# Input norm's scale and shift moved to the copies of hT, loads reordered, and matmuls on zeros at the start, in a hybrid decoder layer

## The chip, the cores and the metric

The kernel runs on one core of one Trainium2 chip. The metric is the device time of one launch in microseconds (us). Before the change three runs gave 636.04, 637.04 and 637.18 us, so a median of 637.04 us.

## The reference

One layer of a decoder trunk over 256 tokens of 1024 channels, all in fp32. What matters here is its beginning:

```python
h = layer_norm(x, ln_in_g, ln_in_b)          # (x - mean) * rsqrt(var + eps) * g + b
for l in range(DEPTH):                       # DEPTH = 1
    proj = h @ w_in[l] + b_in[l]
    (conv_in, r_q, r_f, r_i, r_g, a_q, a_c, i_q, i_k, i_w, gate_in) = jnp.split(proj, split_points, axis=-1)
    ...                                      # conv module, gated recurrence, sparse attention
    h = layer_norm(DEEPNORM_ALPHA * h + merged @ w_out[l], ln_mix_g[l], ln_mix_b[l])
    ...                                      # 32 experts, top 4, and one shared expert; last layer norm
```

So the normalised h is used twice: transposed, as an operand of every product with `w_in`, and much later as it is, in the residual sum.

## The kernel before, in words

The 256 tokens are two blocks of 128 (`TB = 2`). `h` holds them token-major (128 partitions x 2 x 1024); `hT` holds the transpose, channels on the partitions, 8 pieces of 128 channels by 256 tokens. The program is written out by hand, one instruction list for each engine, and semaphores tie the lists together; nothing is reordered by a scheduler.

At the start VectorE (DVE) takes block 0 and then block 1 through `layer_norm` (L730): two `bn_stats`, `bn_aggr`, a small `tensor_scalar` that asks GpSimd (POOL) for a power of -0.5 (L442), then `(h - mean) * gain` (L741) and `* rstd + bias` (L745) over 1024 columns. The gain and bias, broadcast over 128 partitions, are loaded by ScalarE's queue ahead of block 1 of x and the constants (L514 to L516).

TensorE (PE) first waits for all small parameters and the constants (L1161 to L1163), transposes the parameter rows and makes the table of position biases (L1164 to L1167), and then transposes h, 8 pieces for each block, into PSUM (`transpose_h`, L1143). ScalarE (ACT) and VectorE copy the pieces out of PSUM to `hT` (L509, L511, L753).

From there PE works in "turns" numbered t, which use PSUM bank t % 2 in alternation; `s_turn` counts those done and `s_free` those whose bank is read out. Turn 0 is the token-major product for the latent c and the indexer's weights (`tokm`, L1157); turn 1 the indexer's q (`feat`, L1149); turn 2 its k (L1185); turns 3 to 6 the conv input (c = 0 to 3), turns 7 to 10 the attention q, 11 and 12 the forget gate, and so on. After turn 6 VectorE picks the top keys of block 1 and starts on the conv taps (L837); it joins the attention logits at L852.

Weights come through SyncE's (SP's) queue in items of 1.8 to 2 MB into a ring of six slots; item 0 serves turns 0 to 2, items 1 and 2 turns 3 to 6. Item n from the seventh on is issued when the turn that frees its slot is done. The first six are not held back, but for one wait, that the row-bias loads of GpSimd's queue have landed, ahead of item 1 (L386). In the last half of the kernel 16 pairs of experts follow one another, and their weights are issued as slots come free (L409 to L414).

Of the kernel before, what the change touches and what calls it, by code (L numbers as in the profile page):

```python
# [68 lines left out]
def build(nc, x, ln_in_g, ln_in_b, w_in, b_in, conv_dw, conv_b, conv_ln_g, conv_ln_b, w_conv_proj,  # L69
# [7 lines left out]
    with ctx:  # L77
# [286 lines left out]
        def _(sp):  # L364
            sp.dma_start(h[:, 0, :], x[0, 0:P, :]).then_inc(s_x[0], 16)

# [17 lines left out]
            for n, (src, k, w) in enumerate(stream):  # L384
                if n == 1:
# [9 lines left out]
                dst = slot(n, k, w)  # L395
                if n == 0:
                    dst = dst[:, :, NH_I:N_IDX_COLS]
                sp.dma_start(dst, src).then_inc(s_w[n % WSLOTS], 16)
# [98 lines left out]
        def _(act):  # L497
# [28 lines left out]
            act.wait_ge(s_lbv, 1)
            nc.scalar.activation(lb, lb, ACT.Exp).then_inc(s_lba, 1)
            act.wait_ge(s_lbv, 2)
            nc.scalar.activation(lb_a, lb_a, ACT.Ln)
            link(nc.scalar.activation(lb_ln, lb, ACT.Ln, bias=1.0, scale=-1.0))  # L530
            act.sem_inc(s_lba, 1)
# [172 lines left out]
        def _(dve):  # L704
# [51 lines left out]
            dve.wait_ge(s_pr, 1)  # L756
            link(V.tensor_scalar(params[:, B_GATE:B_GATE + 24], params[:, B_GATE:B_GATE + 24], 0.5, None, ALU.mult))
            link(V.tensor_tensor(lb, params[:, B_GAM:B_GAM + 4], params[:, B_GAM:B_GAM + 4], ALU.subtract))
            dve.sem_inc(s_lbv, 1)
            dve.wait_ge(s_lba, 1)  # L760
            link(V.reciprocal(lb_ln, lb))
            link(V.tensor_tensor(lb, lb, lb_ln, ALU.mult))
            link(V.tensor_tensor(lb, lb, lb, ALU.subtract))
            link(V.tensor_scalar(lb_a, lb, TINY, None, ALU.max))
            dve.sem_inc(s_lbv, 1)
            dve.wait_ge(s_lba, 2)
            link(V.tensor_scalar(lb, lb, TINY, OFF, ALU.is_lt, ALU.mult))
            link(V.tensor_tensor(lb_a, lb_a, lb, ALU.add))
# [361 lines left out]
        def _(pe):  # L1130
# [32 lines left out]
            pe.wait_ge(s_con, 16)  # L1163
            T.transpose(banks(6)[:, 0:79], prow[0:79, :], consts[0:79, 0, 0:79])  # L1164
            for c in range(4):
                T.transpose(banks(7)[:, c * TAPS:(c + 1) * TAPS], dw_rows[0:TAPS, c * P:(c + 1) * P], consts[0:TAPS, 0, 0:TAPS])
            T.matmul(banks(6)[0:NH_A, 128:512], relb[0:NBUCKET, :], buckets[0:NBUCKET, :], start=True, stop=True).then_inc(s_prT, 1)  # L1167
            for b in range(TB):
                transpose_h(s_h, s_hTp, b)
# [392 lines left out]
```

## Time and profile before

| | |
|---|---|
| runs, us | 636.04, 637.04, 637.18 |
| the profiled execution's own time | 635.36 us |
| its span, first to last instruction | 633.6 us |
| PE busy | 596.4 us (94%) |
| DVE busy | 265.0 us (42%) |
| ACT busy | 116.1 us (18%) |
| DMA | 154.23 MB, mean 243 GB/s |

The span is what the rows count from: their times are us after the first instruction, and 1.8 us of the execution lie around it. A fp32 matmul of this kernel stands as two records, so the 16 matmuls of one turn are "x32"; a transpose is one record. The chain of waits gives the time between the ends of pieces that follow one another; the timeline gives each instruction's own duration, which overlaps with its neighbour's.

### The profile page before, as it was taken

What the parts mean: (1) busy time and instruction counts of PE and PEld (TensorE: products, weight loads), DVE (VectorE), ACT (ScalarE), POOL (GpSimd) and SP (SyncE); (2) the same over time, 40 slices, a digit from 0 to 9 for tenths busy, and PEclk for the clock granted to TensorE, in tenths of its full rate; (3) what the DMA queues carried; (4) which work ended last, traced back from release to release, by engine and by line L of the source; (5) the groups of instructions that cost most, each with busy time, mean ns of one, the idle gap of its engine ahead of it and who ended that gap; (6) DMA issues with size and microseconds to landing.
All of it is one profiled execution on the core that took longest, in us unless ns stands there. A gap on an engine that the chain in (4) does not pass through costs nothing.

```text
span 633.6 us, 7281 instructions
## 1 busy us (share of the span) xinstructions
PE 596.4 (94%) x3047; PEld 402.6 (64%) x3047; DVE 265.0 (42%) x524; ACT 116.1 (18%) x221; POOL 25.7 (4%) x37
## 2 busy tenths in 40 slices
PE   1999999999999999999999999999999999999990
PEld 0888888856799998888845854444455444444330
DVE  4305899779798932311133422121212122111226
ACT  0311111752312220000001301111111111111110
POOL 5010000000000001000000000000000000000001
PEclk9999999999999999999999999999999999999996
DMA  8994745132300059376097148999999999999611
GB/s 285 388 381 173 271 177 185 47 145 107 133 1 1 1 190 340 118 267 222 13 389 284 45 141 334 395 394 393 395 394 393 394 394 393 394 393 394 251 55 67
DMA packets 64965, 154.23 MB, mean 243 GB/s; under 512 B 1614, under 2 KB 2756, under 8 KB 64932
## 3 DMA queue, kind: packets, MB, share of 16 engines
q1 hardware_dynamic: 62868, 147.11, 62.7%
q0 software_dynamic: 1488, 4.62, 2.2%
q10 hardware_dynamic: 576, 2.03, 1.0%
...
q14 instruction: 8, 0.07, 0.0%
HBM read 152.69 MB, written 1.06 MB: 243 GB/s over the span
## 4 chain that ended last, share of the span: by engine, by line
PE 88%; DVE 5%; ACT 3%; DMA 2%; issue 1%; POOL 0%; POOLq 0%; ACTq 0%; DVEq 0%
PE ps L1149 35%; PE ps L1449 17%; PE ps L1464 9%; PE ps L1413 5%; PE ps L1157 5%; PE ps L1434 5%; PE ps L1288 2%; DMA consts<-in_c_f 2%; PE ps L1375 2%; PE ps L1471 1%; PE ps L1261 1%; PE ps L1143 1%; PE ps L1423 1%; ACT pool L582 1%; PE ps L1494 1%
## 5 line engine op out<-in xcount | busy, mean ns | idle before, releaser
L1149 PE MATMUL ps<-hT,ring 128*128 128x256 f32 x864 | 192.0, 380 | 0.3 <-DVEq L889 0.3
L1149 PEld LDWEIGHTS ps<-hT,ring 128*128 128x128 f32 x864 | 163.0, 190 | 23.6 <-issue 2.2
L1449 PE MATMUL ps<-ring,pool 128*64 128x512 f32 x320 | 70.4, 592 | 0.0
L1097 DVE TENSOR_TENSOR y_low<-ps,y_high 128x512 fp32r<-128x512 f32 x32 | 22.1, 692 | 78.4 <-ACT y_high L690 78.4
L1449 PEld LDWEIGHTS ps<-ring,pool 128*64 128x64 f32 x320 | 23.5, 137 | 45.2 <-issue 45.2
L1082 DVE SCALAR_TENSOR_TENSOR pool<-pool,ps 128x256 f32<-128x256 f32 x16 | 7.7, 480 | 99.8 <-ACT pool L683 99.8
L837 DVE SCALAR_TENSOR_TENSOR pool<-pool 128x256 f32<-128x256 f32 x120 | 47.8, 475 | 0.3
L1149 PE MATMUL ps<-pool,ring 128*128 128x256 f32 x192 | 45.4, 379 | 0.0
L1449 PE MATMUL ps<-pool 128*64 128x512 f32 x192 | 42.3, 593 | 0.0
L1149 PEld LDWEIGHTS ps<-pool,ring 128*128 128x128 f32 x192 | 36.5, 190 | 5.0
L1464 PE MATMUL ps<-ring,consts 128*64 128x512 f32 x160 | 36.5, 598 | 0.0
L940 DVE SCALAR_TENSOR_TENSOR pool<-pool,ps 128x256 f32<-128x256 f32 x16 | 6.7, 421 | 67.9 <-ACT pool L636 67.9
L1413 PE MATMUL ps<-one_hot,h_high 128*128 128x256 f32 x128 | 32.6, 294 | 0.8 <-DVE pool L1060 0.8
L690 ACT CAST y_high<-ps 128x512 fp32r<-128x512 f32 x32 | 18.8, 586 | 74.5 <-PE ps L1464 74.5
L1413 PEld LDWEIGHTS ps<-one_hot,h_high 128*128 128x128 f32 x128 | 24.0, 188 | 12.6 <-issue 11.6
L1449 PEld LDWEIGHTS ps<-pool 128*64 128x64 f32 x192 | 13.7, 137 | 27.6 <-issue 27.6
L1413 PE MATMUL ps<-one_hot,h_low 128*128 128x256 f32 x128 | 30.7, 279 | 0.0
L1157 PE MATMUL ps<-ring,pool 128*128 128x512 f32 x64 | 27.8, 592 | 0.0
L1434 PE MATMUL ps<-y_high,token_of 128*128 128x512 f32 x64 | 27.0, 421 | 0.3 <-DVE y_low L1097 0.3
L636 ACT ACTIVATE pool<-ps,params 128x256 f32<-128x256 f32 x24 | 11.3, 469 | 80.1 <-PE ps L1149 80.1
L1434 PE MATMUL ps<-y_low,token_of 128*128 128x512 f32 x64 | 25.3, 396 | 0.0
L683 ACT ACTIVATE pool<-ps 128x256 f32<-128x256 f32 x16 | 6.2, 385 | 104.1 <-PE ps L1449 104.1
...
## 6 DMA issues: line engine op xcount, KB each, us to landing
ring<-in_w_expert_gu SPq DMA_DIRECT2D x20, 2048.0 KB, 17.9
ring<-in_w_in SPq DMA_DIRECT2D x14, 2048.0 KB, 13.1
pool<-in_w_expert_gu SPq DMA_DIRECT2D x12, 2048.0 KB, 17.4
ring<-in_w_expert_dn SPq DMA_DIRECT2D x10, 2048.0 KB, 17.3
pool<-in_w_expert_dn SPq DMA_DIRECT2D x6, 2048.0 KB, 17.3
ring<-in_w_out SPq DMA_DIRECT2D x2, 2048.0 KB, 14.1
ring<-in_w_att_proj SPq DMA_DIRECT2D x1, 2048.0 KB, 7.6
ring<-in_w_conv_proj SPq DMA_DIRECT2D x1, 2048.0 KB, 7.7
```

What stands on the lines that cost most here:

```text
L636: nc.scalar.activation(gate_tmp[:, n % 2, :], banks(t % 2)[:, 0:SEQ], ACT.Tanh, scale=0.5, bias=col(B_GATE + 8 * BRANCH[br][0] + m)).then_ ...
L690: nc.scalar.copy(y_high[:, half * 512:(half + 1) * 512], banks(half)).then_inc(s_yh, 1)
L837: ins = V.scalar_tensor_tensor(conv[:, c, :], src, dw[:, c, k:k + 1], conv[:, c, :], ALU.mult, ALU.add)
L1097: V.tensor_tensor(y_low[:, half * 512:(half + 1) * 512], banks(half), y_high[:, half * 512:(half + 1) * 512].bitcast(F32), ALU.subtract).t ...
L1149: ins = T.matmul(dst, w[:, k, c0:c0 + m], src[:, k, :], start=(k == 0), stop=(k == nk - 1))
L1157: ins = T.matmul(dst, src[:, k, b * P:(b + 1) * P], w[:, k, c0:c0 + n], start=(k == 0), stop=(k == nk - 1))
L1288: ins = T.matmul(banks(bk, 2)[:, m * P:(m + 1) * P], Y[:, m * P:(m + 1) * P], X[:, m * P:(m + 1) * P], start=True, stop=True)
L1375: ins = T.matmul(banks(t % 2)[:, f * SEQ + b * P:f * SEQ + (b + 1) * P], w[:, k, (2 * g + f) * P:(2 * g + f + 1) * P], hT[:, k, b * P:(b + ...
L1413: ins = T.matmul(banks(0, 2)[:, k * SEQ:(k + 1) * SEQ], part_[:, b, c], one_hot[g % 2][:, b, :], start=(b == 0 and m == 0), stop=(b == 1 a ...
L1434: ins = T.matmul(banks(4 + 2 * b + half), token_of[p % 2][:, b * P:(b + 1) * P], part_[:, half * 512:(half + 1) * 512], start=False, stop= ...
L1449: ins = T.matmul(banks(2)[e * CAP:(e + 1) * CAP, :], xT[:, p % 3, k, e * CAP:(e + 1) * CAP], w[:, k, :], start=(k == 0), stop=(k == KD - 1))
L1464: ins = T.matmul(banks(half)[e * CAP:(e + 1) * CAP, :], hidT[:, f * P + e * CAP:f * P + (e + 1) * CAP], w[:, e, f, half * 512:(half + 1) * ...
```

## The change

1. The ln_in gain and bias no longer go into `h` at the start. They are loaded as rows too (16 rows of 128), transposed by PE to two sets of 8 columns of `params`, and applied per channel at the copies of hT out of PSUM, which are now 12 VectorE `tensor_scalar` and 4 ScalarE `activation` instructions of 128 columns.
2. Block 0 is normalised by VectorE in one `tensor_scalar` (subtract the mean, times rstd), block 1 by ScalarE: its sum, its sum of squares about the mean, and then one `activation`. The power for both stays on GpSimd.
3. The token-major `h`, which the residual needs, gets gain and bias later: four VectorE instructions of 1024 columns, two after `conv_in(0)` and two after `conv_in(1)`. Their broadcast rows are loaded by GpSimd's queue after the second power, to another place (`gb_in`).
4. Loads: x block 1 is first on ScalarE's queue; of the constants the identity is a load of its own, ahead of the rest; on SyncE's queue x block 0, the two sets of gain and bias rows and item 0 go ahead of the parameter rows.
5. PE starts with 9 matmuls of 256 columns on zeros, and the transposes of the parameters and the bias table move from ahead of the transposes of h to behind turn 1.
6. The lower bound's small chain (three ACT and eight DVE instructions) moves behind the reading of turn 0 on VectorE and behind `evac(1)` on ScalarE.

```diff
+        ln_scratch = r1[:, 0:D]
+        gb_in = r1[:, 3072:3072 + 2 * D].rearrange("p (a d) -> p a d", a=2)
+        zeros = r1[:, 5120:5120 + SEQ]
...
+        ln_rows = ls[:, 1024 - P:1024]
+        LN_G, LN_B = 96, 104
...
             sp.dma_start(h[:, 0, :], x[0, 0:P, :]).then_inc(s_x[0], 16)
+            for i, a in enumerate((ln_in_g, ln_in_b)):
+                sp.dma_start(ln_rows[8 * i:8 * i + 8, :], a.rearrange("(m p) -> m p", p=P)).then_inc(s_lnr, 16)
+            sp.dma_start(slot(0, KD, N_IDX_COLS)[:, :, NH_I:N_IDX_COLS], stream[0][0]).then_inc(s_w[0], 16)
...
-            for b in range(TB):
-                power(rstd[:, b:b + 1])
+            power(rstd[:, 0:1])
+            pool_e.wait_ge(s_st, 1)
+            pool_e.tensor_tensor(rstd[:, 1:2], rstd[:, 1:2], minus_half, ALU.pow).then_inc(s_pout, 1)
+            for i, a in enumerate((ln_in_g, ln_in_b)):
+                pool_e.dma_start(gb_in[:, i, :], rows(a, D)).then_inc(s_gb, 16)
             power(crs)
...
-            for i, a in enumerate((ln_in_g, ln_in_b)):
-                act.dma_start(gb[:, i, :], a.rearrange("(a n) -> a n", a=1).to_broadcast((P, D))).then_inc(s_gb[i], 16)
             act.dma_start(h[:, 1, :], x[0, P:SEQ, :]).then_inc(s_x[1], 16)
-            act.dma_start(consts[:, :, :], c_f32).then_inc(s_con, 16)
+            act.dma_start(consts[:, 0, :], c_f32[:, 0, :]).then_inc(s_id, 16)
+            act.dma_start(consts[:, 1:7, :], c_f32[:, 1:7, :]).then_inc(s_con, 16)
+
+            act.wait_ge(s_x[1], 16)
+            link(nc.scalar.activation(ln_scratch, h[:, 1, :], ACT.Copy, accum_out=mv[:, 1, 0:1]))
+            link(nc.scalar.activation(mv[:, 2, 0:1], mv[:, 1, 0:1], ACT.Copy, scale=-1.0 / D))
+            link(nc.scalar.activation(ln_scratch, h[:, 1, :], ACT.Square, bias=mv[:, 2, 0:1], accum_out=mv[:, 1, 1:2]))
+            nc.scalar.activation(rstd[:, 1:2], mv[:, 1, 1:2], ACT.Copy, scale=1.0 / D, bias=EPS).then_inc(s_st, 1)
+            act.wait_ge(s_pout, 2)
+            link(nc.scalar.activation(mv[:, 3, 0:1], mv[:, 2, 0:1], ACT.Copy, scale=rstd[:, 1:2]))
+            nc.scalar.activation(h[:, 1, :], h[:, 1, :], ACT.Identity, scale=rstd[:, 1:2], bias=mv[:, 3, 0:1]).then_inc(s_h, 1)
+            act.wait_ge(s_hTp, 2)
+            for k in range(4):
+                ins = nc.scalar.activation(hT[:, k, P:SEQ], banks(4)[:, k * P:(k + 1) * P], ACT.Identity,
+                                           scale=col(LN_G + k), bias=col(LN_B + k))
+            ins.then_inc(s_hT[1], 1)
...
-            for b in range(TB):
-                dve.wait_ge(s_x[b], 16)
-                layer_norm(h[:, b, :], b, s_h, gb_ready=((s_gb[0], 16), (s_gb[1], 16)))
-            dve.wait_ge(s_h, 2)
+            V.memset(zeros, 0.0).then_inc(s_zero, 1)
             step(V.memset(u_pad[:, :, 0:TAPS - 1], 0.0))
+            dve.wait_ge(s_x[0], 16)
+            for half in range(2):
+                step(V.bn_stats(stats[:, half, :], h[:, 0, half * 512:(half + 1) * 512]))
+            sync()
+            link(V.bn_aggr(mv[:, 0, :], stats[:, 0:2, :].rearrange("p a s -> p (a s)")))
+            ask_rsqrt(rstd[:, 0:1], mv[:, 0, 1:2])
+            dve.wait_ge(s_lnp, 1)
+            link(V.tensor_copy(params[:, LN_G:LN_G + 16], banks(7)[:, 0:16]))
+            dve.wait_ge(s_pout, rs[0])
+            V.tensor_scalar(h[:, 0, :], h[:, 0, :], mv[:, 0, 0:1], rstd[:, 0:1], ALU.subtract, ALU.mult).then_inc(s_h0, 1)
+            rs[0] += 1
+
+            def hT_in(b, k):
+                return V.tensor_scalar(hT[:, k, b * P:(b + 1) * P], banks(2 + 2 * b + k // 4)[:, k % 4 * P:(k % 4 + 1) * P],
+                                       col(LN_G + k), col(LN_B + k), ALU.mult, ALU.add)
+
+            dve.wait_ge(s_hTp, 1)
+            for k in range(KD):
+                ins = hT_in(0, k)
+            ins.then_inc(s_hT[0], 1)
             dve.wait_ge(s_hTp, 2)
-            V.tensor_copy(hT[:, 4:8, P:SEQ], banks(5).rearrange("p (k t) -> p k t", k=4)).then_inc(s_hT[1], 1)
-
+            for k in range(4, KD):
+                ins = hT_in(1, k)
+            ins.then_inc(s_hT[1], 1)
...
             conv_in(0)
-            conv_in(1)
+            dve.wait_ge(s_gb, 32)
+            dve.wait_ge(s_h, 1)
+            for b in range(TB):
+                link(V.tensor_tensor(h[:, b, :], h[:, b, :], gb_in[:, 0, :], ALU.mult))
+                step(V.tensor_tensor(h[:, b, :], h[:, b, :], gb_in[:, 1, :], ALU.add))
+                if b == 0:
+                    conv_in(1)
             top_keys(0)
...
-            pe.wait_ge(s_par, 16 * 10)
+            pe.wait_ge(s_zero, 1)
+            for _ in range(9):
+                T.matmul(banks(0)[:, 0:SEQ], zeros[:, 0:P], zeros, start=True, stop=True)
+            pe.wait_ge(s_lnr, 32)
+            pe.wait_ge(s_id, 16)
+            T.transpose(banks(7)[:, 0:16], ln_rows[0:16, :], consts[0:16, 0, 0:16]).then_inc(s_lnp, 1)
+            transpose_h(s_h0, s_hTp, 0, 1)
+            transpose_h(s_h, s_hTp, 1, 1)
+
+            arrived(pe, 0)
             pe.wait_ge(s_rp, 16 * 4)
...
```

PE's list at its start, before. `ps` is PSUM, `ring` the weight slots, `pool` the large scratch area in which small parameters stand; "x16" counts matmuls or transposes here, not records.

```order
L1164 MATMUL ps<-consts,pool 128x79
L1166 MATMUL ps<-consts,pool 128x31 x4
L1167 MATMUL ps<-pool 8x384
L1143 MATMUL ps<-consts,h 128x128 x16
L1157 MATMUL ps<-ring,hT 128x132 x16
L1149 MATMUL ps<-hT,ring 128x256 x16
L1185 MATMUL ps<-hT,ring 64x256 x16
```

And now (other line numbers, since the file has grown): L1208 is the zeros, L1211 the gain and bias rows, L1188 the transposes of h, L1202 turn 0, L1194 turn 1, L1227 to L1230 the parameters, L1234 turn 2.

```order
L1208 MATMUL ps<-pool 128x256 x9
L1211 MATMUL ps<-consts,pool 128x16
L1188 MATMUL ps<-consts,h 128x128 x16
L1202 MATMUL ps<-ring,hT 128x132 x16
L1194 MATMUL ps<-hT,ring 128x256 x16
L1227 MATMUL ps<-consts,pool 128x79
L1229 MATMUL ps<-consts,pool 128x31 x4
L1230 MATMUL ps<-pool 8x384
L1234 MATMUL ps<-hT,ring 64x256 x16
```

The three parameter rows stood ahead of everything; they now stand between turn 1 and turn 2.

VectorE's list at its start, before:

```order
L735 BN_STATS stats<-h 128x6 x2
L737 BN_AGGR mv<-stats 128x2
L722 TENSOR_SCALAR rstd<-mv 128x1
L741 SCALAR_TENSOR_TENSOR h<-h,mv,pool 128x1024
L745 SCALAR_TENSOR_TENSOR h<-h,rstd,pool 128x1024
L735 BN_STATS stats<-h 128x6 x2
L737 BN_AGGR mv<-stats 128x2
L722 TENSOR_SCALAR rstd<-mv 128x1
L741 SCALAR_TENSOR_TENSOR h<-h,mv,pool 128x1024
L745 SCALAR_TENSOR_TENSOR h<-h,rstd,pool 128x1024
L751 MEMSET pool 128x4x30
L753 COPY hT<-ps 128x4x128
```

And now:

```order
L768 MEMSET pool 128x256
L769 MEMSET pool 128x4x30
L772 BN_STATS stats<-h 128x6 x2
L774 BN_AGGR mv<-stats 128x2
L743 TENSOR_SCALAR rstd<-mv 128x1
L777 COPY params<-ps 128x16
L779 TENSOR_SCALAR h<-h,mv,rstd 128x1024
L783 TENSOR_SCALAR hT<-ps,params 128x128 x12
```

Block 1 has left this list but for 4 of the 12 copies, and the two passes over a block have become one.

VectorE's list later, at the conv input (`conv_in` is L791 before and L830 now), before and then now:

```order
L785 SCALAR_TENSOR_TENSOR pool<-pool,small 128x128 x2
L791 SCALAR_TENSOR_TENSOR pool<-ps,params,pool 128x256 x2
L800 TENSOR_SCALAR pool<-pool 128x128
L803 SCALAR_TENSOR_TENSOR pool<-pool 128x128 x3
L808 TENSOR_TENSOR pool<-pool,consts 128x128
```

```order
L830 SCALAR_TENSOR_TENSOR pool<-ps,params,pool 128x256
L861 TENSOR_TENSOR h<-h,pool 128x1024
L862 TENSOR_TENSOR h<-h,pool 128x1024
L830 SCALAR_TENSOR_TENSOR pool<-ps,params,pool 128x256
L861 TENSOR_TENSOR h<-h,pool 128x1024
L862 TENSOR_TENSOR h<-h,pool 128x1024
L839 TENSOR_SCALAR pool<-pool 128x128
```

Four instructions over 1024 columns now stand ahead of the first `top_keys`.

## Rows read from the trace of the kernel before

**Rows 1.** Chain of waits, first 42 us: start, us, what.

```profile
2.14 11.92 DMA consts<-in_c_f
...
14.20 0.37 PE ps L1164
...
15.13 1.37 PE ps L1167 x2
16.50 3.40 PE ps L1143 x16
19.91 3.60 PE ps L1157 x32
23.51 6.91 PE ps L1149 x32
30.41 3.60 PE ps L1185 x32
34.02 7.10 PE ps L1149 x32
```

**Rows 2.** Timeline, norm of block 0, a later power; in brackets idle before, releaser.

```profile
6.50 1.29 DVE L735 BATCH_NORM_STATS2 stats<-h 128x6 f32<-128x512 f32 x2 [6.50 <-DMA h<-in_x]
8.06 0.15 DVE L722 TENSOR_SCALAR rstd<-mv 128x1 f32<-128x1 f32 x1
8.37 1.47 POOL L442 TENSOR_TENSOR rstd<-rstd,small 128x1 f32<-128x1 f32 x1 [2.16 <-DVE rstd L722]
25.62 0.70 POOL L442 TENSOR_TENSOR small<-small 128x2 f32<-128x2 f32 x1 [10.74 <-DVE small L722]
```

**Rows 3.** DMA issues (count, KB, us to landing); last, SyncE's issues in the timeline.

```profile
ring<-in_w_in SPq DMA_DIRECT2D x1, 1792.0 KB, 12.5
pool<-in_ln_in_g ACTq DMA_DIRECT2D x1, 512.0 KB, 5.9
...
ring<-in_w_in SPq DMA_DIRECT2D x1, 2048.0 KB, 14.5
...
5.29 36.17 SPq L398 DMA_DIRECT2D ring<-in_w_in  x7
14.06 5.62 SPq L398 DMA_DIRECT2D ring<-in_w_in  x2
```

**Rows 4.** Stages: busy us (count) of PE, PEld, DVE, ACT, POOL; granted clock; DMA share; GB/s.

```profile
1.50:6.00 4.50, 0.00 (x0) 0.00 (x0) 0.00 (x0) 1.28 (x1) 4.50 (x8) 1.00 0.75 245
6.00:13.50 7.50, 0.00 (x0) 0.00 (x0) 6.00 (x11) 0.00 (x0) 1.82 (x4) 1.00 1.04 333
13.50:18.00 4.50, 3.80 (x15) 2.35 (x16) 2.41 (x3) 0.74 (x3) 1.38 (x1) 1.00 1.06 389
```

**Rows 5.** Stages at the end (same columns), and a later group of transposes in the chain.

```profile
619.30:623.00 3.70, 0.00 (x0) 0.00 (x0) 3.60 (x7) 0.00 (x0) 0.00 (x0) 1.00 0.02 4
623.00:624.00 1.00, 0.00 (x0) 0.00 (x0) 0.45 (x2) 0.00 (x0) 0.00 (x0) 0.87 0.00 0
...
335.12 0.87 PE ps L1143 x8
```

**Rows 6.** Timeline, single instructions by which new ones are sized.

```profile
128.60 1.70 ACT L597 ACTIVATE pool<-pool,small 128x256 f32<-128x256 f32 x4 [0.38 <-DVE pool L867]
129.78 1.14 DVE L873 TENSOR_SCALAR pool<-pool,small 128x256 f32<-128x256 f32 x4
132.21 1.06 ACT L600 ACTIVATE pool<-pool 128x1024 f32<-128x1024 f32 x1 [1.91 <-DVE pool L875]
23.61 0.29 DVE L774 TENSOR_TENSOR pool<-ps,pool 128x128 f32<-128x128 f32 x1 [0.28 <-PE ps L1157]
57.12 0.23 DVE L813 TENSOR_SCALAR pool<-pool 128x128 f32<-128x128 f32 x1
```

**Rows 7.** Timeline, VectorE at the conv input and where it joins the attention.

```profile
64.32 0.48 DVE L791 SCALAR_TENSOR_TENSOR pool<-ps,params,pool 128x256 f32<-128x256 f32 x1 [6.12 <-ACT pool L553]
107.12 1.22 DVE L852 SCALAR_TENSOR_TENSOR pool<-ps,pool 128x1024 f32<-128x1024 f32 x1 [1.40 <-PE ps L1230]
```

More of the change, by code:

```diff
@@ L384, in _ @@
             for n, (src, k, w) in enumerate(stream):
+                if n == 0:
+                    continue
                 if n == 1:
@@ L394, in _ @@
                     sp.wait_ge(s_turn, free_at[n - WSLOTS])
[L395 to L398, printed above, removed]
+                sp.dma_start(slot(n, k, w), src).then_inc(s_w[n % WSLOTS], 16)
             sp.wait_ge(s_turn, T_OUT)
@@ L521, in _ @@
             nc.scalar.copy(bdist[0:NH_A, :], banks(6)[0:NH_A, 128:512]).then_inc(s_bd, 1)
-            for b in range(TB):
-                hT_out(s_hTp, s_hT, b)
             act.wait_ge(s_pr, 2)
[L526 to L531, printed above, removed]
             def evac(t, outs, sem_out):
@@ L545, in _ @@
             evac(1, [(qiT[:, 0, :], col(B_QI)), (qiT[:, 1, :], col(B_QI + 1))], s_qk)
+            act.wait_ge(s_lbv, 1)
+            nc.scalar.activation(lb, lb, ACT.Exp).then_inc(s_lba, 1)
+            act.wait_ge(s_lbv, 2)
+            nc.scalar.activation(lb_a, lb_a, ACT.Ln)
+            link(nc.scalar.activation(lb_ln, lb, ACT.Ln, bias=1.0, scale=-1.0))
+            act.sem_inc(s_lba, 1)
             evac(2, [(kiT, col(B_KI))], s_qk)
@@ L745, in layer_norm @@
                 V.scalar_tensor_tensor(t, t, rstd[:, i:i + 1], bias, ALU.mult, ALU.add).then_inc(done, 1)
-            for b in range(TB):
-                dve.wait_ge(s_x[b], 16)
-                layer_norm(h[:, b, :], b, s_h, gb_ready=((s_gb[0], 16), (s_gb[1], 16)))
-            dve.wait_ge(s_h, 2)
+            V.memset(zeros, 0.0).then_inc(s_zero, 1)
             step(V.memset(u_pad[:, :, 0:TAPS - 1], 0.0))
-            dve.wait_ge(s_hTp, 2)
-            V.tensor_copy(hT[:, 4:8, P:SEQ], banks(5).rearrange("p (k t) -> p k t", k=4)).then_inc(s_hT[1], 1)
@@ L756, in _ @@
[L756 to L768, printed above, removed]
+            dve.wait_ge(s_x[0], 16)
[4 more added lines that the diff above has]
+            ask_rsqrt(rstd[:, 0:1], mv[:, 0, 1:2])
@@ L786, in _ @@
                                        ALU.mult, ALU.mult).then_inc(s_cr, 1)
+            dve.wait_ge(s_pr, 1)
+            link(V.tensor_scalar(params[:, B_GATE:B_GATE + 24], params[:, B_GATE:B_GATE + 24], 0.5, None, ALU.mult))
+            link(V.tensor_tensor(lb, params[:, B_GAM:B_GAM + 4], params[:, B_GAM:B_GAM + 4], ALU.subtract))
+            dve.sem_inc(s_lbv, 1)
+            dve.wait_ge(s_lba, 1)
+            link(V.reciprocal(lb_ln, lb))
+            link(V.tensor_tensor(lb, lb, lb_ln, ALU.mult))
+            link(V.tensor_tensor(lb, lb, lb, ALU.subtract))
+            link(V.tensor_scalar(lb_a, lb, TINY, None, ALU.max))
+            dve.sem_inc(s_lbv, 1)
+            dve.wait_ge(s_lba, 2)
+            link(V.tensor_scalar(lb, lb, TINY, OFF, ALU.is_lt, ALU.mult))
+            link(V.tensor_tensor(lb_a, lb_a, lb, ALU.add))
             def conv_in(c):
@@ L1137, in start_turn, with transpose_h @@
                 turns_on[t % 2] += 1
-            def transpose_h(ready, done, b):
-                pe.wait_ge(ready, b + 1)
+            def transpose_h(ready, done, b, value):
+                pe.wait_ge(ready, value)
                 for k in range(KD):
@@ L1158, in tokm @@
                 return ins
-            pe.wait_ge(s_par, 16 * 10)
-            pe.wait_ge(s_rp, 16 * 4)
[L1163 to L1169, printed above, removed]
-            arrived(pe, 0)
+            pe.wait_ge(s_zero, 1)
[7 more added lines that the diff above has]
+            arrived(pe, 0)
+            pe.wait_ge(s_rp, 16 * 4)
             wI = slot(0, KD, N_IDX_COLS)
@@ L1181, in _ @@
             feat(banks(1)[:, SEQ:2 * SEQ], wI, NH_I + 2 * P).then_inc(s_turn, 1)
+            pe.wait_ge(s_par, 16 * 10)
+            T.transpose(banks(6)[:, 0:79], prow[0:79, :], consts[0:79, 0, 0:79])
+            for c in range(4):
+                T.transpose(banks(7)[:, c * TAPS:(c + 1) * TAPS], dw_rows[0:TAPS, c * P:(c + 1) * P], consts[0:TAPS, 0, 0:TAPS])
+            T.matmul(banks(6)[0:NH_A, 128:512], relb[0:NBUCKET, :], buckets[0:NBUCKET, :], start=True, stop=True).then_inc(s_prT, 1)
             start_turn(2)
@@ L1363, in _ @@
                     if b == 1 and half == 0:
-                        transpose_h(s_h2, s_h2Tp, 0)
+                        transpose_h(s_h2, s_h2Tp, 0, 1)
             def shared_up(g, b):
@@ L1383, in _ @@
             shared_up(0, 0)
-            transpose_h(s_h2, s_h2Tp, 1)
+            transpose_h(s_h2, s_h2Tp, 1, 2)
             pe.wait_ge(s_ro, 32)
```

4 lines of the change are left out of this document (2 added, 2 removed).

## The prediction

> **What bounds the kernel now.** I read the busy times first: PE 94% of the span. So a time that falls must be PE idle, PE work that is not needed, or PE work at half speed. The chain of waits says where the start of that is: PE does nothing until 14.20, when the constants have landed; it then makes the parameter columns and the bias table until 16.50, transposes h until 19.90, does turn 0 until 23.51, turn 1 until 30.41, turn 2 until 34.02, and from there runs on without a pause that counts until 107 [rows 1]. The first 34 us are therefore the place, and a start of turn 3 that comes G earlier moves all behind it by G, as long as nothing else there is tied to absolute time.
>
> Two things could be: weights and VectorE. Item 0 is issued at 5.29 and lands 12.5 later, at 17.8; item 2, which turn 3 needs, is issued at 14.06 and lands at 28.6 [rows 3], 5.4 ahead of turn 3. VectorE, which carries the next joint of the chain at 107.12, sat idle only 1.40 there, but 6.12 ahead of `conv_in(3)` at 64.32, which is released by PE's turn 6 through ScalarE [rows 7]. So its work from 64.32 on moves with PE, and what is added ahead of that has 6.12 of room.
>
> In the transposes the clock matters. The 16 at 16.50 took 3.40, 213 ns each; eight later ones took 0.87, 109 ns each [rows 1, 5]. The first are at the lower level (1.2 GHz), though the clock column reads 1.00 in that stretch [rows 4]; turn 0 behind them runs at 3.60 for 32 records of 132 columns, 113 ns each, the upper level (2.4 GHz). So PE needed some 5.4 us from its first work to the upper level, and the transposes were part of that work.
>
> **The change part by part.**
>
> *Norm of block 0.* Data at 6.50, statistics to 8.21 as before. The power took 1.47 beside a 1024-column VectorE instruction and 0.70 beside none [rows 2]; VectorE now has only the 16-column copy then, so 0.70 to 1.47, taken 0.9: 9.3. The normalising `tensor_scalar` of 1024 columns isn't in the trace. 128 columns took 0.23 and 256 took 0.285 (four in 1.14) [rows 6], a slope of 0.43 ns a column, so 0.62; the other bound is 1.22, an instruction of 1024 columns with two tensor inputs [rows 7]. I take 0.65, the nearest in kind: h block 0 at 10.0. The wait for the gain and bias columns lies in it: their rows need a load of two small pieces, a transpose and a copy of 0.2, behind the zeros.
>
> *Zeros.* Nine matmuls of 256 columns. At the lower level a record of 384 columns took 0.68 (two in 1.37) [rows 1], so 0.46 for 256 columns, 0.92 for a matmul, 8.2 for nine; if the clock rises some 5.4 in, about 7. They start once VectorE has set the zeros, at 1.2 or so, and end at 8 to 9.5. Whatever ends by 10.0 is free; the upper bound, 9.5 plus transpose and copy of 0.5, is just that.
>
> *Transposes and copies of block 0.* 0.87 at the upper level, 1.70 at the lower: 11.0 or 11.9. Then eight VectorE instructions of 128 columns out of PSUM. One such with two inputs took 0.29 [rows 6]; eight are 1.8 to 2.3, where one copy by ScalarE did it before. hT block 0 at 13.1, bounds 12.6 and 15.
>
> *Block 1.* x is now first on ScalarE's queue, where the first load took 5.9 to land [rows 3], so data at 6.6. Two passes of 1024 columns at 1.06 [rows 6] and 0.1 for the sum each, four small ones of 0.2: statistics at 9.5; the power behind block 0's, 0.7 to 1.5: 10.6; small one and normalising pass, 1.4: 12.0; transposes 0.9: 13.0. Then four copies on each of two engines: VectorE's from 13.1, 1.1; ScalarE's four at 0.43 for 256 columns less 128 columns (1.70 for four; 0.83 ns a column by 1.06 for 1024), so 0.32 each, 0.45 if a second per-partition operand costs as much again as the overhead beyond the columns: 1.3 to 1.8. Block 1 ready at 14.3 to 14.9. It has until turn 0 is through block 0, so it costs nothing; the cover is gone if turn 0 starts before 12.9. The Trainium skill (ScalarE: Activation LUTs, What ACT_TABLE_LOAD costs) gives 186 ns plus 0.833 per column and about 93 ns for each per-partition operand, less 93 of overlap. By it four copies take some 1.6, inside the same bounds, and the sum stays.
>
> *Item 0.* Up to 17.8 the DMA engines had moved 245 x 4.5, 333 x 7.5 and 389 x 4.3, together 5.27 MB [rows 4]. The broadcast gain and bias, 1.05 MB, now come later; that leaves 4.22 MB, of which 3.60 were moved by 13.5, so 15.1 at the old rate. Item 0 is issued at about 2.1 in place of 5.29, and the share was 0.75 of 1.04 from 1.5 to 6.0 [rows 4], idle worth up to 1.25; less that, 13.9. The bounds: 3.86 MB (the loads' own sizes) gives 12.9; the broadcast rows, issued by GpSimd at about 11 and sharing the engines, up to 15. I take 13.9. So turn 0 waits for item 0, not for hT: it starts at 13.9.
>
> *Turns 0 to 2.* 3.6 + 0.1 of handing over: 17.6; turn 1, 6.9: 24.5. The parameter group was 2.3 at the lower level (14.20 to 16.50) [rows 1] and now stands on the path at the upper one: 1.15, from 0.7 to 1.2. Its wait is for the parameter rows, which follow item 0 on their queue, and is over by 24. Turn 2, 3.6: turn 3 starts at 29.3 in place of 34.0. What is queued behind the group is `evac(1)` and `evac(2)` on ScalarE; the first has all of turn 2 to free bank 1, and the lower bound's chain between them (about 2.7 with a table load) delays `evac(2)` to about 30.5, which bank 0 needs at 36.
>
> *Items 1 and 2.* Item 1 is still held for GpSimd's row loads, so issued at about 13.6. The bytes ahead of the end of item 2 are the same, and up to 1.25 of idle is filled: 27.3 to 28.6, ahead of 29.3. It would bind from G = 5.4 up.
>
> *Gain and bias on the token-major h.* Four instructions of 1.22: 4.9 on VectorE. Two lie behind `conv_in(0)`, where it waits for `conv_in(1)` anyway; two delay `top_keys(0)` by 2.5, inside the 6.12 of rows 7. Price nothing; with the cover gone, up to 2.5. Their rows land by about 22 and are wanted at 37.
>
> *Sum.* Profiled: 635.36 - (34.0 - 29.3) = 630.7. The median of the runs lies 1.7 above the profiled execution, so 637.04 - 4.7 = 632.3 is what I forecast.
>
> **The rivals.**
>
> *The clock falls back between the zeros and turn 0.* For it: PE has only 17 transposes, some 2 us of work, from about 8 to 13.9. The last matmul of the kernel ended by 619.3, the clock still read 1.00 to 623, and 0.87 from 623 to 624, so it fell at about 623.7, after 4.4 of rest [rows 5]. Against it: from the zeros to the first transposes are only 1 to 2 us. If it falls, and comes back as late behind the start of dense work as at the start of the kernel (5.4), turn 0 and part of turn 1 run at half speed for that long, which loses 2.7: 635.0. The Trainium skill (TensorE: Matmul & The Clock Gate, Part 4: PE-mode transpose) states that transposes don't count as PE's being busy. By that rule this rival is the outcome, with its 635.0. The trace speaks against the rule so far: the clock rose behind 3.40 of nothing but transposes [rows 1].
>
> *Item 0 is late.* The transfers of three queues share the engines, and which comes first isn't told by sizes. At 16 it costs 2.1: 634.4. Against it: a byte count that leaves 15 at most.
>
> *The gain is swallowed at the joint.* If VectorE's list up to 107 doesn't move with PE, only its idle 1.40 is won: 635.6. Against it: the 6.12 of waiting for PE at 64.32.
>
> *Slower: the clock stays low.* If the zeros don't raise it and scattered work doesn't either, all from 13.9 runs at half speed until it rises at T. That costs (T - 13.9) / 2, and decides against the change from T = 23.3; at T = 30 the time is 640.4. For it: PE's early work is now thin, and on zeros. Against it: turns 0 and 1 are denser than what raised the clock before.
>
> **How the numbers follow.** Forecast 0.66, clock falls back 0.15, item 0 late 0.09, swallowed 0.06, slower 0.04. A measurement of this kernel tells about 0.2% (1.3 us) from no change. The first three are faster, with a small tail of the second inside the bound; the fourth stands on the bound. With a little for what I haven't seen: faster 0.88, same 0.07, slower 0.05. The forecast's bounds (item 0 at 12.9 to 15, the group 0.7 to 1.2, item 2) give 630.6 to 633.6; the range reaches on to the two rivals beside it, 630.2 to 635.2.
>
> **What would show it.** Zeros ending by 9.5; h block 0 at about 10; turn 0's first record at about 13.9, started by item 0's landing; its 32 records in 3.6; the group at 24.5 in about 1.15; turn 3 at 29.3; idle at the two conv joints unchanged but for 2.5. I am wrong if turn 0 takes over 5, if turn 3 waits for item 2, or if VectorE at its joint with the attention comes last without having waited.

## The result: no gain, a loss of 0.2%

The changed kernel took 637.37 us (median of 20 runs, 636.25 to 639.81); the kernel before, on the same chip, 636.08 us (20 runs). The ratio is 1.0019, 95% interval 1.0012 to 1.0026: slower by about 1.2 us. The interval leaves out 1, so the loss, though small, is clear of the noise. The forecast was 632.3 us, with a range of 630.2 to 635.2, so both the size and the sign were wrong.

The chain of waits of the changed kernel, its first 42 us (start, us, what); L1202 is turn 0, L1194 a turn of `feat`, L1227 to L1230 the parameter group, L1234 turn 2:

```profile
1.92 15.80 DMA ring<-in_w_in
17.73 0.04 issue
17.77 5.63 PE ps L1202 x32
23.40 6.91 PE ps L1194 x32
30.30 0.07 PE ps L1227
30.37 0.36 PE ps L1229 x4
30.73 0.74 PE ps L1230 x2
31.47 3.60 PE ps L1234 x32
35.07 7.10 PE ps L1194 x32
```

Read against [rows 1]: turn 0 starts at 17.77 in place of 19.91, so 2.14 are won; it takes 5.63 in place of 3.60, 2.03 lost; turns 1 and 2 take what they took; the group's 1.17 now lies between them. Together turn 3 starts 1.05 later, at 35.07 in place of 34.02, and the span grew from 633.6 to 634.7, the same 1.1. Behind turn 3 nothing was won or lost. So the whole question is the first 35 us, and in it why turn 0 starts at 17.77 and why it is slow.

The timeline around it (start, us, engine, line, what, in brackets the idle time before and who ended it):

```profile
1.20 5.68 PE L1208 MATMUL ps<-pool 128*128 128x256 f32 x18 [1.20 <-DVE pool L768]
8.20 0.81 DVE L779 TENSOR_SCALAR h<-h,mv,rstd 128x1024 f32<-128x1024 f32 x1 [0.76 <-POOL rstd L449]
9.07 1.09 PE L1188 MATMUL ps<-consts,h 128*128 128x128 f32 x8 [2.02 <-DVE h L779]
9.41 0.58 POOL L466 DMA_DIRECT2D pool<-in_ln_in_g  x1
10.20 2.64 DVE L783 TENSOR_SCALAR hT<-ps,params 128x128 f32<-128x128 f32 x8 [1.19 <-PE ps L1188]
11.11 1.96 PE L1188 MATMUL ps<-consts,h 128*128 128x128 f32 x8 [0.95 <-ACT h L534]
13.10 1.51 ACT L537 ACTIVATE hT<-ps,params 128x128 f32<-128x128 f32 x4 [2.05 <-PE ps L1188]
17.77 5.63 PE L1202 MATMUL ps<-ring,hT 128*128 128x132 f32 x32 [4.71 <-DMA ring<-in_w_in]
```

The norm does what the change wanted, and more: all of hT is there at 13.10 + 1.51 = 14.6. PE then stands for 4.71 and is released by the DMA of item 0. The transposes of block 0 took 1.09, those of block 1 1.96: between them the clock has fallen. The stages show it (busy us of PE, PEld, DVE, ACT, POOL, then granted clock, DMA share, GB/s):

```profile
9.00:11.00 2.00, 1.09 (x8) 0.86 (x8) 0.81 (x4) 1.48 (x2) 1.53 (x3) 1.00 1.01 249
11.00:12.00 1.00, 0.89 (x4) 0.90 (x5) 1.00 (x4) 0.05 (x1) 0.00 (x0) 0.58 0.98 360
14.00:17.70 3.70, 0.00 (x0) 0.00 (x0) 0.47 (x2) 0.61 (x2) 0.00 (x0) 0.50 1.04 386
20.00:21.00 1.00, 1.00 (x6) 1.00 (x6) 0.00 (x0) 0.00 (x0) 0.00 (x0) 0.50 1.06 391
21.00:22.00 1.00, 1.00 (x9) 1.00 (x9) 0.00 (x0) 0.00 (x0) 0.00 (x0) 0.80 1.06 391
```

0.58 in the stage from 11 to 12 and 0.50 behind it: the clock went to the lower level (1.2 GHz) at about 11.2, some 4.3 after the last matmul on zeros, though nine transposes lay between, and came back inside turn 0, at about 21.4.

And the landings (count, KB each, us from issue to landing):

```profile
ring<-in_w_in SPq DMA_DIRECT2D x1, 1792.0 KB, 15.8
pool<-in_ln_in_g POOLq DMA_DIRECT2D x1, 512.0 KB, 7.1
pool<-in_ln_in_b POOLq DMA_DIRECT2D x1, 512.0 KB, 8.4
```

Item 0 was issued 3.4 earlier than in [rows 3], took 15.8 in place of 12.5, and landed at 17.7 in place of 17.8. The gain and bias rows, issued at 9.4 and 10.0, landed at 16.5 and 18.4: right across it.

### The profile page after: what moved, and what is told of

Its sections match the earlier page's. It is cut to its first block, busy times and chain, and to the rows that moved or that the text cites. A ratio compares the mean times of both kernels' runs of the same rounds, so it can differ in the third digit from the quotient of the medians.

```text
span 634.7 us, 7343 instructions
## 1 busy us (share of the span) xinstructions
PE 602.8 (95%) x3066; PEld 407.9 (64%) x3066; DVE 267.7 (42%) x534; ACT 120.1 (19%) x231; POOL 24.9 (4%) x39
## 4 chain that ended last, share of the span: by engine, by line
PE 87%; DVE 5%; ACT 3%; DMA 2%; issue 1%; POOL 0%; POOLq 0%; SPq 0%; DVEq 0%; ACTq 0%
PE ps L1194 34%; PE ps L1498 17%; PE ps L1513 9%; PE ps L1202 5%; PE ps L1462 5%; PE ps L1483 5%; DMA ring<-in_w_in 2%; PE ps L1337 2%; PE ps L1424 2%; PE ps L1520 1%; PE ps L1310 1%; PE ps L1472 1%; ACT pool L603 1%; PE ps L1543 1%; PE ps L1234 1%
## 5 line engine op out<-in xcount | busy, mean ns | idle before, releaser
L1194 PE MATMUL ps<-hT,ring 128*128 128x256 f32 x864 | 192.0, 380 | 0.3 <-DVEq L934 0.3
L1194 PEld LDWEIGHTS ps<-hT,ring 128*128 128x128 f32 x864 | 163.0, 190 | 23.6 <-issue 2.2
L1194 PE MATMUL ps<-pool,ring 128*128 128x256 f32 x192 | 45.3, 379 | 0.0
L1194 PEld LDWEIGHTS ps<-pool,ring 128*128 128x128 f32 x192 | 36.5, 190 | 5.0
L1462 PE MATMUL ps<-one_hot,h_high 128*128 128x256 f32 x128 | 32.6, 294 | 0.9 <-DVE pool L1105 0.9
L711 ACT CAST y_high<-ps 128x512 fp32r<-128x512 f32 x32 | 18.7, 585 | 74.6 <-PE ps L1513 74.6
L1498 PEld LDWEIGHTS ps<-pool 128*64 128x64 f32 x192 | 13.7, 137 | 27.6 <-issue 27.6
L1202 PE MATMUL ps<-ring,pool 128*128 128x512 f32 x64 | 27.8, 592 | 0.0
## 6 DMA issues: line engine op xcount, KB each, us to landing
ring<-in_w_expert_gu SPq DMA_DIRECT2D x20, 2048.0 KB, 17.8
pool<-in_w_expert_gu SPq DMA_DIRECT2D x12, 2048.0 KB, 17.4
ring<-in_w_out SPq DMA_DIRECT2D x2, 2048.0 KB, 14.7
```

What stands on the lines that cost most here:

```text
L711: nc.scalar.copy(y_high[:, half * 512:(half + 1) * 512], banks(half)).then_inc(s_yh, 1)
L1194: ins = T.matmul(dst, w[:, k, c0:c0 + m], src[:, k, :], start=(k == 0), stop=(k == nk - 1))
L1202: ins = T.matmul(dst, src[:, k, b * P:(b + 1) * P], w[:, k, c0:c0 + n], start=(k == 0), stop=(k == nk - 1))
L1462: ins = T.matmul(banks(0, 2)[:, k * SEQ:(k + 1) * SEQ], part_[:, b, c], one_hot[g % 2][:, b, :], start=(b == 0 and m == 0), stop=(b == 1 a ...
L1498: ins = T.matmul(banks(2)[e * CAP:(e + 1) * CAP, :], xT[:, p % 3, k, e * CAP:(e + 1) * CAP], w[:, k, :], start=(k == 0), stop=(k == KD - 1))
```

## The experiments

Theory: two losses. The broadcast gain and bias, now behind the second power, share the DMA engines with item 0 and hold it to its old landing; and PE's gap in front of it lets the clock fall, so that turn 0 runs half cold. With the group's 1.17 on the path they make the loss. Rivals: item 0 is slow by itself; turn 0 is slow for another reason; the zeros carry over or do harm.

All ratios are to the kernel before, run beside them on the same chip. A trace is one execution.

**e1_gb_late**

```diff
             pool_e.tensor_tensor(rstd[:, 1:2], rstd[:, 1:2], minus_half, ALU.pow).then_inc(s_pout, 1)
+            pool_e.wait_ge(s_w[0], 16)
             for i, a in enumerate((ln_in_g, ln_in_b)):
                 pool_e.dma_start(gb_in[:, i, :], rows(a, D)).then_inc(s_gb, 16)
```

> The changed kernel with one wait more: GpSimd issues the broadcast gain and bias (1.05 MB) only when item 0 has landed. Theory 'shared engines': in the changed kernel these rows, issued at 9.4 and 10.0, took the engines' time from item 0 between 10 and 17.7, so item 0 now lands near 14.7, turn 0 starts there, still at the lower clock (5.6), and turn 3 starts 3 us earlier than in the changed kernel: about 634.5, ratio to before 0.998. Rival 'item 0 by itself': it is its own 1792-byte packets and the many small loads that take until 17; then item 0 lands at 17 or later and the ratio stays at 1.002.

Measured: 635.05 us, ratio 0.9985 (0.9976 to 0.9994). In its timeline PE at turn 0 and GpSimd at the rows that now wait:

```profile
15.50 5.54 PE L1203 MATMUL ps<-ring,hT 128*128 128x132 f32 x32 [3.10 <-DMA ring<-in_w_in]
15.74 0.58 POOL L467 DMA_DIRECT2D pool<-in_ln_in_g  x1 [6.09 <-DMA ring<-in_w_in]
32.64 7.17 PE L1195 MATMUL ps<-hT,ring 128*128 128x256 f32 x32
```

Item 0 lands at 15.4 with the same issue, 2.3 earlier; turn 3 starts 2.4 earlier; the time is 0.34% (2.2 us) under the changed kernel's. The shared-engines theory holds for 2.3 of the 3.8 by which item 0 missed my 13.9. The expected 14.7 wasn't reached, so something of "by itself" is left. Turn 0 is as slow as in the changed kernel, as expected.

**e2_keep_warm**

```diff
             transpose_h(s_h0, s_hTp, 0, 1)
+            for _ in range(2):
+                T.matmul(banks(0)[:, 0:SEQ], zeros[:, 0:P], zeros, start=True, stop=True)
             transpose_h(s_h, s_hTp, 1, 1)
+            for _ in range(12):
+                T.matmul(banks(0)[:, 0:SEQ], zeros[:, 0:P], zeros, start=True, stop=True)
```

> The changed kernel with 2 matmuls on zeros between the transposes of block 0 and block 1 and 12 behind block 1, ahead of the wait for item 0. Theory 'the clock fell in the gap': PE is kept at work from 9 to 17.5, the clock stays at the upper level from its first rise on, the transposes of block 1 take 0.9 in place of 2.0, turn 0 takes 3.7 in place of 5.6, and the time falls by 1.9: ratio 0.999. Rival 'turn 0 is slow for another reason (operands on the way, the late weights)': turn 0 stays above 5 and the ratio at 1.002.

Measured: 635.82 us, ratio 0.9999 (0.9988 to 1.0009), 0.2% under the changed kernel. PE's timeline:

```profile
11.19 1.09 PE L1188 MATMUL ps<-consts,h 128*128 128x128 f32 x8
12.12 5.35 PE L1217 MATMUL ps<-pool 128*128 128x256 f32 x24
18.75 3.87 PE L1202 MATMUL ps<-ring,hT 128*128 128x132 f32 x32 [1.28 <-DMA ring<-in_w_in]
```

Turn 0 takes 3.87 in place of 5.63, block 1's transposes 1.09 in place of 1.96. The clock was the reason, and 1.8 its price. The time fell by 1.3 only (0.2%); in this execution item 0 landed at 18.7. In the five traces with the rows beside item 0 (the changed kernel, e2, e3, e5, e6) it landed at 17.7, 18.7, 18.7, 19.0 and 18.4, so 17.7 was an early one.

**e3_group_in_gap**

```diff
-            sp.dma_start(slot(0, KD, N_IDX_COLS)[:, :, NH_I:N_IDX_COLS], stream[0][0]).then_inc(s_w[0], 16)
...
+            sp.dma_start(slot(0, KD, N_IDX_COLS)[:, :, NH_I:N_IDX_COLS], stream[0][0]).then_inc(s_w[0], 16)
             def load_item(p, j):
...
             transpose_h(s_h, s_hTp, 1, 1)
+            pe.wait_ge(s_rp, 16 * 4)
+            pe.wait_ge(s_par, 16 * 10)
+            T.transpose(banks(6)[:, 0:79], prow[0:79, :], consts[0:79, 0, 0:79])
+            ...                                        # the rest of the group, and gone behind turn 1
```

> The changed kernel with the parameter rows loaded ahead of item 0 on SyncE's queue, as before the change, and the parameter group (transposes and bias table) ahead of turn 0, behind the transposes of h, where PE waits for item 0. Theory 'the group is on the path since the change': the 1.17 between turn 1 and turn 2 goes, item 0 lands at about 17.7 though issued 4 us later, since bytes and not the issue decide; ratio 1.000. Rival 'the issue decides': item 0 lands at 19 or later and the gain is lost or turned round, ratio 1.002 to 1.005.

Measured: 637.96 us, ratio 1.0029 (1.0018 to 1.0040), which overlaps with the changed kernel's interval: no gain, and inside the range that the rival expected (1.002 to 1.005). Its timeline:

```profile
5.56 0.41 SPq L383 DMA_DIRECT2D ring<-in_w_in  x1
18.76 5.55 PE L1202 MATMUL ps<-ring,hT 128*128 128x132 f32 x32 [5.58 <-DMA ring<-in_w_in]
31.15 3.67 PE L1235 MATMUL ps<-hT,ring 128*64 128x256 f32 x32
```

The group is gone from between turns 1 and 2 (24.15 to 31.15 is turn 1 alone), and item 0, issued at 5.56 in place of 1.92, landed at 18.7. That is inside the spread of landings with the early issue (17.7 to 19.0), between the two expectations, so the two theories are told apart only in part. By the traces 3.6 of issue are worth at most 1. By the ratios they are worth more: without the group's 1.17 the time should have fallen by 0.2%, and it didn't fall. The pair e9 and e4 below is the cleaner one, as it differs by this same edit with the rows out of the way: item 0 landed at 16.2 with the early issue and at 16.0 with the late one, and the time fell by about 1. There the issue cost next to nothing.

**e4_all_three**: the three edits together, with 4 matmuls on zeros behind the group in place of 12.

> The three edits together (with 4 zero matmuls behind the group). If they add up: item 0 lands near 14.5, turn 0 takes 3.7 at the upper clock, no group before turn 2, which ends at 28.9; item 2, behind the broadcast rows, lands at about 29.4 and then binds turn 3: 5.6 less than the changed kernel, about 631.5, ratio 0.993. Rival: item 2 gets later by as much as item 0 gets earlier (the 1.05 MB have only moved), and turn 3 starts at 31 or later: ratio 0.995 to 0.997.

Measured: 632.40 us, ratio 0.9945 (0.9933 to 0.9958). Its timeline:

```profile
16.00 3.87 PE L1203 MATMUL ps<-ring,hT 128*128 128x132 f32 x32 [0.35 <-DMA ring<-in_w_in]
26.70 3.67 PE L1240 MATMUL ps<-hT,ring 128*64 128x256 f32 x32
30.31 7.17 PE L1195 MATMUL ps<-hT,ring 128*128 128x256 f32 x32
```

Turn 3 starts at 30.31, 3.6 before that of the kernel before and 4.7 before the changed one's. With the three losses gone the change wins, by 3.6 of the 4.7 that were forecast. The ratio fell between the two expectations. Item 0 came at 16.0, not 14.5; item 2 was issued at about 12.8 and took 17.4, so it landed at 30.2, 1.6 later than in [rows 3] and just before turn 3.

**e5_transposes_first**: the 9 matmuls on zeros replaced by transposes.

```diff
-            for _ in range(9):
-                T.matmul(banks(0)[:, 0:SEQ], zeros[:, 0:P], zeros, start=True, stop=True)
-            pe.wait_ge(s_lnr, 32)
             pe.wait_ge(s_id, 16)
+            for _ in range(28):
+                T.transpose(banks(0)[:, 0:P], zeros[:, 0:P], ident)
+            pe.wait_ge(s_lnr, 32)
```

> The changed kernel with its 9 matmuls on zeros replaced by 28 transposes of zeros (against the identity), so that from about 6.2 to the end of block 1's transposes PE does nothing but transposes. Theory 'transposes raise the clock' (before the change it rose behind 3.4 us of them): a transpose falls from 213 to 109 ns before block 1's are done, and the granted clock reads 1.00 there. Rival 'transposes don't count' (in the changed kernel it fell 4.5 after the zeros though 17 transposes lay between): all 45 take 213 ns, the clock rises only inside turn 0, and turn 0 takes 5.6 or more. The time is 637 to 638 in both, since item 0 lands at 17.7 anyway.

Measured: 638.15 us, one run. PE's timeline and the stages (columns as above):

```profile
6.51 4.84 PE L1209 MATMUL ps<-consts,pool 128*128 128x128 f32 x28 [6.51 <-DMA consts<-in_c_f]
12.62 1.97 PE L1188 MATMUL ps<-consts,h 128*128 128x128 f32 x16 [1.12 <-DVE h L779]
19.09 5.98 PE L1202 MATMUL ps<-ring,hT 128*128 128x132 f32 x32 [4.50 <-DMA ring<-in_w_in]
...
9.00:10.00 1.00, 1.00 (x8) 1.00 (x7) 0.00 (x0) 0.45 (x2) 1.00 (x2) 1.00 1.14 284
10.00:11.00 1.00, 1.00 (x12) 1.00 (x11) 0.00 (x0) 1.00 (x1) 0.56 (x2) 1.00 0.78 220
16.00:18.00 2.00, 0.00 (x0) 0.00 (x0) 1.67 (x6) 0.13 (x1) 0.00 (x0) 0.65 1.02 357
```

From 6.51 on there are only transposes, and behind 10.0 they come faster: 12 in the stage from 10 to 11 against 8 in the one ahead of it, and the 16 of h in 1.97, 123 ns each. So transposes raise the clock. (The column reads 1.00 ahead of the first rise too, as in [rows 4]; the durations decide.) It fell at about 16.6 in the wait for item 0, and turn 0 took 5.98.

**e6_no_zeros**: the 9 matmuls on zeros left out.

> The changed kernel without its 9 matmuls on zeros. Theory 'they are spent before they are needed': the transposes of block 0 take 1.7 in place of 0.9, which is hidden behind item 0; turn 0 is at the lower clock as with them; the time stays, ratio 1.002. Rival 'they carry over': turn 0 and turn 1 get slower by 1 to 2 more, ratio 1.004.

Measured: 638.20 us, ratio 1.0021 (1.0008 to 1.0034), against 1.0019 with them. PE's timeline:

```profile
9.03 4.02 PE L1188 MATMUL ps<-consts,h 128*128 128x128 f32 x16 [2.27 <-DVE h L779]
18.47 6.86 PE L1202 MATMUL ps<-ring,hT 128*128 128x132 f32 x32 [5.42 <-DMA ring<-in_w_in]
```

The 16 transposes take a little over 4, all at the lower level, and still end 5.4 before item 0. The zeros buy nothing that can be measured in the changed kernel. Turn 0 took 6.86, since the clock rose only at its end. As this is one execution, and the ratio is no worse, the row alone isn't a price.

**e7_before_warm**: the kernel before with nothing but matmuls on zeros.

```diff
+            V.memset(zeros, 0.0).then_inc(s_zero, 1)
             for b in range(TB):
                 dve.wait_ge(s_x[b], 16)
...
+            pe.wait_ge(s_zero, 1)
+            for _ in range(24):
+                T.matmul(banks(0)[:, 0:SEQ], zeros[:, 0:P], zeros, start=True, stop=True)
             pe.wait_ge(s_par, 16 * 10)
```

> One part alone: the kernel before with 24 matmuls on zeros (a memset of the zeros ahead of them) from 1.2 to about 14, where PE waited for the constants. If the clock is what they are for: the parameter group takes 1.2 in place of 2.3, the transposes 0.9 each in place of 1.7, turn 0 then waits for hT and item 0 (17.8) and starts at 18.2 in place of 19.9; turn 3 at 32.3 in place of 34.0; ratio 0.997. Rival 'the norm on VectorE bounds turn 0': h block 1 is there at 16.25 and its way through transposes and copies ends at 18.5 or later, ratio 0.998 to 1.000.

Measured: 634.21 us, ratio 0.9969 (0.9960 to 0.9979). PE's timeline:

```profile
1.20 13.21 PE L1165 MATMUL ps<-pool 128*128 128x256 f32 x48 [1.20 <-DVE pool L748]
15.72 1.97 PE L1145 MATMUL ps<-consts,h 128*128 128x128 f32 x16
18.01 3.85 PE L1159 MATMUL ps<-ring,hT 128*128 128x132 f32 x32 [0.32 <-DMA ring<-in_w_in]
32.31 5.88 PE L1151 MATMUL ps<-hT,ring 128*128 128x256 f32 x26
```

Group and transposes run at the upper level and end at 17.7; turn 0 starts at 18.01, released by item 0 at 17.95. It is nearly a tie, since the copy of block 0's hT ended at 17.87. One part of the change, done alone and filling the whole gap, is worth 0.3%, and with it the kernel before has nothing left to wait for but item 0. That shows the same from the other side: as long as item 0 lands there, an hT that is earlier still can win nothing.

**e8_item0_alone**: e4 with less beside the first weights, and with 2 matmuls on zeros behind the group in place of 4.

```diff
+            pool_e.dma_start(ri_bias, ...).then_inc(s_ri, 16)        # was ahead of the first power
             pool_e.wait_ge(s_bd, 1)
             pool_e.dma_start(bias_ap, bdist[0:NH_A, :]).then_inc(s_bdd, 16)
+            pool_e.wait_ge(s_w[2], 16)
+            for i, a in enumerate((ln_in_g, ln_in_b)):
+                pool_e.dma_start(gb_in[:, i, :], rows(a, D)).then_inc(s_gb, 16)
...
             ins.then_inc(s_hT[1], 1)
+            act.dma_start(consts[:, 1:7, :], c_f32[:, 1:7, :]).then_inc(s_con, 16)
```

> The kernel of e4_all_three with less beside item 0 and items 1 and 2: the constants but for the identity are issued behind the copies of hT, the broadcast row bias of 256 KB behind the latent's norm, and the gain and bias rows only when item 2 has landed; 2 zero matmuls behind the group. If item 0's landing goes by what is beside it: it lands at 13.7 to 14.5 in place of 16.0, turn 0 waits for the last copy of hT (14.4) instead, item 2 lands at 27 to 28, turn 3 starts at 28.5: 1.8 less than e4, ratio 0.992. Rival 'the issue and the early rate bound it': item 0 lands at 15.5 or later and the ratio stays at 0.994.

Measured: 631.47 us, ratio 0.9922 (0.9909 to 0.9936), the fastest of all. Its timeline:

```profile
5.28 0.41 SPq L383 DMA_DIRECT2D ring<-in_w_in  x1
15.04 3.87 PE L1205 MATMUL ps<-ring,hT 128*128 128x132 f32 x32 [0.25 <-DMA ring<-in_w_in]
29.35 7.17 PE L1197 MATMUL ps<-hT,ring 128*128 128x256 f32 x32
102.52 1.22 DVE L898 SCALAR_TENSOR_TENSOR pool<-ps,pool 128x1024 f32<-128x1024 f32 x1 [1.41 <-PE ps L1287]
```

Item 0 lands at 15.0, 1.0 before e4's, which is between the two expectations (13.7 to 14.5, and 15.5 or later); the ratio is the one expected. Turn 3 starts at 29.35, which is the 29.3 that I had forecast for the change. VectorE joins the attention with 1.41 of idle, as in [rows 7]: the rest moved rigidly with it.

**e9_late_and_warm**: e1's wait, and 2 + 7 matmuls on zeros, nothing else.

> The changed kernel with only the two smaller edits: GpSimd's gain and bias rows wait for item 0, and 2 + 7 matmuls on zeros fill PE from block 0's transposes to item 0's landing (15.4 in e1_gb_late). If the two losses are separate they add: e1's 0.34% (0.9985 against 1.0019) and e2's 0.20%. Turn 0 starts at 15.7 and takes 3.7, turn 3 starts at 31.0, 4.0 earlier than in the changed kernel: ratio 0.996. Rival 'one of the two took the place of the other': the ratio is that of e1_gb_late alone, 0.9985, or above.

Measured: 633.13 us, ratio 0.9960 (0.9945 to 0.9976), which is the ratio expected. Turn 0 started at 16.21 and took 3.87; item 0 came 0.7 later than in e1, and turn 3 at 31.7 in place of the expected 31.0. The 0.59% under the changed kernel is about e1's 0.34% and e2's 0.20% together: the two losses add.

| | item 0 lands | turn 0 takes | turn 3 starts | ratio |
|---|---|---|---|---|
| before | 17.8 | 3.8 | 34.0 | 1 |
| changed | 17.7 | 5.6 | 35.0 | 1.0019 |
| e1, rows late | 15.4 | 5.5 | 32.6 | 0.9985 |
| e2, warm | 18.7 | 3.9 | 34.2 | 0.9999 |
| e3, group in the gap | 18.7 | 5.6 | 34.8 | 1.0029 |
| e9, rows late and warm | 16.2 | 3.9 | 31.7 | 0.9960 |
| e4, all three | 16.0 | 3.9 | 30.3 | 0.9945 |
| e8, and less beside item 0 | 15.0 | 3.9 | 29.4 | 0.9922 |
| e7, before with zeros | 17.9 | 3.9 | 32.3 | 0.9969 |

(Turn 0's and turn 3's times are the timeline's. The landings are those of one execution each; the ratios are of all runs.)

## Why the prediction was wrong, step by step

*What bounds the kernel* was right: the first 34 us, and rigid behind them. Turn 3's start moved by +1.05 and the span by +1.1; in e8 by -4.6 and -4.6.

*Norm of block 0*: forecast 10.0, measured 9.0. Most of the difference is x, which was there at 5.6 in place of 6.5. The power took 0.57 (forecast 0.9), the normalising pass 0.81 (forecast 0.65). *Zeros*: forecast 8 to 9.5, measured 6.9, since the clock rose at about 4.5. *hT of block 0*: forecast 13.1, measured 12.8. *Block 1*: forecast 14.3 to 14.9, measured 14.6, two errors that cancel, which is luck: it started earlier and its transposes ran cold. *The group*: forecast 1.15, measured 1.17.

***Item 0* is the step that failed.** Forecast 13.9, bounds 12.9 to 15, measured 17.7. I subtracted the 1.05 MB of gain and bias from the bytes ahead of item 0, as if moving their issue to about 11 had taken them out of its way, and charged at most 1 for their sharing. They were issued on another queue at 9.4 and 10.0, 8 ahead of item 0's landing, and the engines served both; they landed at 16.5 and 18.4, so most of their bytes moved ahead of item 0's last. e1 measures the term: 2.3 in the landing and 2.2 in the time. The landings scatter (17.7 to 19.0 with the rows beside item 0, 15.4 and 16.2 without them in e1 and e9), so the time is the better measure.

The stages from the start to the landing of item 0, in the changed kernel, in e1 and in the kernel before, show the bytes (columns as above):

```profile
0.00:17.75 17.75, 8.89 (x35) 6.97 (x35) 6.95 (x20) 7.12 (x13) 7.33 (x17) 0.81 0.92 301
0.00:15.45 15.45, 8.51 (x35) 6.62 (x35) 6.92 (x20) 7.12 (x13) 6.26 (x15) 1.00 0.90 273
0.00:17.79 17.79, 3.59 (x14) 2.14 (x15) 8.41 (x13) 2.02 (x4) 8.15 (x15) 1.00 0.88 297
```

Time by the rate in the last column gives 5.3 MB in the changed kernel, as many as in the kernel before, and 4.2 MB in e1. The 4.22 MB of my sum fit e1, and not the change.

The second part is the credit of 1.25 for idle engine time early on. In e1, where the byte count held, item 0 landed at 15.4: 0.3 behind the 15.1 that my sum had ahead of the credit, so it was worth nothing there. The early stretch of the changed kernel did fill (388 GB/s from 3 to 6, in place of 278), but from 6 to 12 the engines, as busy as before, moved 280 and 286 GB/s where they had moved 289 and 357. What makes the rate low there wasn't settled, nor why e1 moved only 190 GB/s, at a DMA share of 0.83, from 14 to 15, right ahead of its landing: bytes alone don't set that. Leaving the constants and the row bias out of it brought 1.0 (e8 against e4).

*Turn 0 at 3.7* failed too: 5.63. This was the rival "the clock falls back", priced at 2.7 and found at 1.8 to 2.0. I gave it 0.15 and "item 0 is late" 0.09, as separate cases, and the case of both together stood nowhere in the range. Whether the one brought the other isn't shown. The clock fell at 11.2 in the changed kernel's trace, ahead of my 13.9, so there it would have fallen with item 0 on time too; with the same work on PE it fell at about 15.6 in e1, just after turn 0 had begun. With item 0 at 17.77 (3.9 late) and the clock's 1.9 my own sum gives 632.3 + 5.8 = 638.1, against a measured 637.4. The rest is the base, a median of three runs: by the 20 runs of the kernel before it is 636.08 - 4.7 + 5.8 = 637.2.

The Trainium skill's statement that transposes don't count as PE's being busy (TensorE: Matmul & The Clock Gate, Part 4: PE-mode transpose) isn't what e5 shows: there the clock rose behind 3.5 of transposes alone. The same page's table of goals (Why this matters for your kernels) advises against idle gaps between bursts of matmuls, as the chip then goes back to half the clock; that agrees with the 0.58 and 0.50 above, and e2 shows that filling the gap holds the upper level.

*Gain and bias on the token-major h* was right: VectorE's list at the conv input had room. *Item 2*: forecast 27.3 to 28.6, it landed at about 29.5 (issued at 13.7, 15.8 under way), later, for the same reason as item 0, and didn't bind as turn 3 was later still.

The rival on the other side, a clock that stays low until 23.3 or later, was not what happened: it rose at 21.4, and the loss needed item 0's landing as well.

Three small slips in the working changed nothing. The bounds of item 0 and the group that the forecast names give about 630.9 to 633.5, not 630.6 to 633.6. A ScalarE copy with a second operand is 0.53 by the rule stated there, not 0.45; the four took 1.51, or 0.38 each. The statistics of block 1 add up to 9.7, not 9.5.
